# A bound on the row index of every expert gather

## The chip, the cores and the metric

The kernel runs on one core of a Trainium2 chip. The core has four compute engines that run side by side: TensorE (PE in the profile; its weight loads are PEld), VectorE (DVE), ScalarE (ACT) and GpSimd (POOL). SyncE (SP) starts plain DMA transfers, GpSimd starts the transfers that gather rows by an index, and 16 DMA engines carry out both. The metric is the device time of one execution in microseconds (us), as the median of repeated runs; lower is better.

## The reference

The program is two transformer blocks in a row on 256 tokens of width 1024. The part that matters here is the feed-forward layer of the first block, which runs twice (layers 0 and 1). Each token scores two sets of 128 sub-keys for 8 heads, takes the 16 best of each, combines them to 16 experts per head, and so picks 8 x 16 = 128 experts out of 128 x 128 = 16384. For each pick a row of `down` and a row of `up` (1024 numbers each) is fetched.

```python
def peer_ffn(h, w_q, sub_keys, down, up):
    ...
    def one_block(xb):
        n = xb.shape[0]
        q = (xb @ w_q).reshape(n, PEER_HEADS, 2, PEER_DHALF)
        s = jnp.einsum('thpk,pnk->thpn', q, sub_keys).astype(jnp.float32)
        s_top, i_top = lax.top_k(s, PEER_TOPK)
        cand_s = s_top[:, :, 0, :, None] + s_top[:, :, 1, None, :]
        cand_i = i_top[:, :, 0, :, None] * PEER_NKEYS + i_top[:, :, 1, None, :]
        best_s, best_pos = lax.top_k(cand_s.reshape(n, PEER_HEADS, -1), PEER_TOPK)
        idx = jnp.take_along_axis(cand_i.reshape(n, PEER_HEADS, -1), best_pos, axis=-1)
        gate = jax.nn.softmax(best_s, axis=-1)
        u = jnp.take(down, idx, axis=0)
        act = jax.nn.gelu(jnp.einsum('thkd,td->thk', u, xb))
        v = jnp.take(up, idx, axis=0)
        return jnp.einsum('thk,thkd->td', (gate * act).astype(v.dtype), v)
```

Both halves of an index lie between 0 and 127, so `idx` lies between 0 and 16383. The rest of the program (attention, pooling, a second block with a mixture of 32 experts) is not touched.

## The kernel before

Every engine has its own list of instructions, written out by hand, and the lists meet through semaphores. The host joins the four tables of the feed-forward layers to one table `experts` of 2 x 16384 = 32768 rows; a row holds one expert's `down` row and its `up` row, 2048 float32 numbers or 8 KB. VectorE computes the indices of layer `l` into `idx_all`, with 16384 times `l` added (L1463), so the largest possible index is 32767.

The tokens lie on the 128 partitions, in two tiles of 128. One gather (L696) fetches for one pick the 128 rows of the 128 tokens of a tile, one row into each partition: 128 x 8 KB = 1 MB (1,048,576 bytes). There are 128 picks x 2 tiles = 256 gathers in a layer and 512 in all, all issued by GpSimd, in order, in one loop that is its whole program. They go into eight slots (`gslot`): four in the memory `arena` and four in two places of the weight ring `ring`, which is why the profile shows two groups of gathers, 260 into `arena` and 252 into `ring`. At the start of a layer six slots are filled at once.

Each pair of gathers then passes through a fixed chain:

- VectorE waits for each gather to land and multiplies the `down` half by the token's input, with a sum (L1479, one instruction of 1024 columns per gather);
- ScalarE applies the gelu and the gate to the pair and writes two diagonal matrices (L894, L898, L903);
- TensorE multiplies each diagonal matrix by the `up` half, two matmuls of 512 columns per gather and eight records per pair in the profile (L2348), adds them up in PSUM, and counts the semaphore `up_used` up by one.

GpSimd waits for `up_used` before it issues the next pair into the two slots that came free. Between the pairs TensorE computes the queries of later picks (L2012) and VectorE their top 16; the indices of a later stretch are announced by `idx_ready`, on which GpSimd also waits every 32 gathers.

Of the kernel before, what the change touches and what calls it, by code (L numbers as in the profile page):

```python
# [34 lines left out]
EXPERTS = 16384  # L35
# [66 lines left out]
def query_no(l, s):  # L102

    return 9 * l + s + 2
# [42 lines left out]
def place_of(n):  # L147

    return n % EARLY_SLOTS if n < 2 * EARLY_SLOTS else (n - EARLY_SLOTS) % GSLOTS


def users(place, n):

    return [m for m in range(n) if place_of(m) == place]


def slot_free(l, n):

    return GROUPS * l + users(place_of(n), n)[-1] // PER + 1
# [67 lines left out]
def program(nc, a, out):  # L227

    ctx = ExitStack()
    with ctx:  # L230
# [99 lines left out]
        idx_all = pe_(NT, PICKS).bitcast(U32)  # L330
# [34 lines left out]
        def dealt(name, c, k=KT):  # L365

            chunks = DEALT[name]
            at = k * sum(n for _, n in chunks[:c])
            return a[name][:, at:at + k * chunks[c][1]].rearrange("p (k n) -> p k n", k=k)
# [83 lines left out]
        def slot(i):  # L453

            _, k, n = loads[i].shape
            return ring[:, slots[i], 0:k * n].rearrange("p (k n) -> p k n", k=k)
# [6 lines left out]
        def gslot(l, n):  # L463

            k = place_of(n)
            if k < 4:
                return G_arena[:, k]
            return ring[:, lent[l][(k - 4) // 2], 2 * D * (k % 2):2 * D * (k % 2) + 2 * D]
# [205 lines left out]
        @block.gpsimd  # L674
        def _(pool):
            for l in range(2):
                for n in range(PICKS * NT):
                    t, at = n // PICKS, n % PICKS
                    if n == 0:
                        pool.wait_ge(S["idx_ready"], 9 * l + 1)  # L680
                    elif n == HEAD:
                        pool.wait_ge(S["idx_ready"], 9 * l + 2)
                    elif n % (2 * HEAD) == 0:
                        pool.wait_ge(S["idx_ready"], 9 * l + n // (2 * HEAD) + 2)
                    if users(place_of(n), n):
                        if n % PER == 0:
                            pool.wait_ge(S["up_used"], slot_free(l, n))
                    elif n == 4 and l == 0:
                        pool.wait_ge(S["pout1"], 4)
                    elif n == 2 * EARLY_SLOTS:  # L690
                        pool.wait_ge(S["pq"], query_no(l, QUERY.index((0, 1))))
                    elif n == 0:
                        pool.wait_ge(S["modp"], 4 + 18 + 2 * l)
                        if l:
                            pool.wait_ge(S["up_used"], GROUPS * l)
                    pool.indirect_dma_start(  # L696
                        out=gslot(l, n), out_offset=None, in_=a["experts"],
                        in_offset=bass.IndirectOffsetOnAxis(ap=idx_all[:, t, at:at + 1], axis=0)).then_inc(
                        S[f"gathered{place_of(n)}"], 16)


# [2143 lines left out]
```

## Time and profile before

| | |
|---|---|
| time, median of 3 runs | 2358.07 us (2356.71 to 2358.24) |
| span of the profiled execution, first to last instruction | 2356.5 us |
| PE busy | 2048.2 us (87%) |
| VectorE busy | 1155.2 us (49%) |
| ScalarE busy | 647.4 us (27%) |
| GpSimd busy | 601.8 us (26%) |
| gathers | 512, from 208.50 us to about 1580 us |

The profile is of an execution of its own. Its device time is not given apart from its span, so the span stands for it: 2356.5 us lies 0.2 us under the fastest timed run and 1.6 us under the median, and these 0.2 to 1.7 us are what lies around the span. Busy shares are averages over stages that have different limits: the first 208 us prepare, the two gather stages follow (with a break of some 60 us between the layers), and the last 776 us are the second block. A gather's busy time on GpSimd is the time in which its descriptors are made, not the time in which its bytes move.

### The profile page before, as it was taken

The page shows a single profiled execution, that of the slowest core. Times are in us where ns is not written, and L with a number is a line of the kernel's source. Part 1 is how long each engine was busy: PE and PEld are TensorE (multiplying, and loading weights), DVE is VectorE, ACT ScalarE, POOL GpSimd, SP SyncE. Part 2 cuts the span into 40 slices and gives each one's busy share as a digit, 9 for nine tenths or more (in the row PEclk, how much of TensorE's full clock was granted, in tenths as well). Part 3 has the DMA queues.
Part 4 walks back from the last instruction along what each step waited for, and adds up shares of the span by engine and source line. Part 5 has one row for each costly group of instructions (what it writes and reads, how often), then busy time and mean ns, then how long its engine had stood idle before and what let it go on. Part 6 is the DMA issues. An engine that isn't in the chain of part 4 may idle for free.

```text
span 2356.5 us, 21481 instructions
## 1 busy us (share of the span) xinstructions
PE 2048.2 (87%) x7609; PEld 981.8 (42%) x7609; DVE 1155.2 (49%) x2857; ACT 647.4 (27%) x1813; POOL 601.8 (26%) x516
## 2 busy tenths in 40 slices
PE   7999998777777888998777777779999999999998
PEld 3455664232323336664223223334445544444443
DVE  2335766676667556766676667544534311111111
ACT  2242333332333222333332333332432210000001
POOL 0001344444444431344444444430000000000000
PEclk9999999999999998999999999999999999999999
DMA  9696999999999987999999999996313399999996
GB/s 391 252 423 246 407 417 420 420 416 422 406 420 413 409 347 293 406 420 421 421 420 417 412 421 412 407 396 262 119 57 135 160 402 427 428 426 428 427 427 262
DMA packets 98201, 860.93 MB, mean 365 GB/s; under 512 B 11406, under 2 KB 11534, under 8 KB 12844
## 3 DMA queue, kind: packets, MB, share of 16 engines
q0 software_dynamic: 73728, 536.90, 55.3%
q1 hardware_dynamic: 24364, 322.62, 32.9%
q8 instruction: 62, 1.02, 0.2%
q14 instruction: 47, 0.39, 0.0%
HBM read 858.44 MB, written 1.05 MB: 365 GB/s over the span
## 4 chain that ended last, share of the span: by engine, by line
PE 55%; DMA 29%; DVE 7%; ACT 4%; issue 3%; POOL 2%; POOLq 0%; SPq 0%; DVEq 0%; ACTq 0%
DMA arena<-in_experts,arena 16%; PE bank L2348 16%; PE bank L2012 15%; DMA ring<-in_experts,arena 9%; PE bank L2699 9%; PE bank L2745 4%; PE bank L2709 2%; PE bank L2116 2%; DVE arena L1479 2%; DMA arena<-in_w_up 2%; ACT arena L903 2%; POOL arena L696 1%; PE bank L2128 1%; POOL ring L696 1%; DVE ring L1479 1%
## 5 line engine op out<-in xcount | busy, mean ns | idle before, releaser
L2348 PE MATMUL bank<-arena 128*128 128x512 f32 x1040 | 486.3, 612 | 128.6 <-ACT arena L903 128.6
L2348 PE MATMUL bank<-ring,arena 128*128 128x512 f32 x1008 | 472.1, 612 | 116.5 <-ACT arena L903 116.4
L696 POOL DMA_INDIRECT arena<-in_experts,arena x260 | 299.8, 1153 | 638.2 <-PE bank L2348 331.7
L1479 DVE SCALAR_TENSOR_TENSOR arena<-arena,h 128x1024 f32<-128x1024 f32 x260 | 318.7, 1226 | 231.1 <-DMA arena<-in_experts,arena 230.1
L1479 DVE SCALAR_TENSOR_TENSOR ring<-ring,h 128x1024 f32<-128x1024 f32 x252 | 308.9, 1226 | 217.0 <-DMA ring<-in_experts,arena 216.4
L696 POOL DMA_INDIRECT ring<-in_experts,arena x252 | 301.8, 1198 | 329.5 <-PE bank L2348 288.4
L2348 PEld LDWEIGHTS bank<-arena 128*128 128x128 f32 x1040 | 191.2, 193 | 401.6 <-ACT arena L903 201.4
L2348 PEld LDWEIGHTS bank<-ring,arena 128*128 128x128 f32 x1008 | 185.5, 193 | 384.2 <-ACT arena L903 193.9
L894 ACT ACTIVATE arena<-arena 128x2 f32<-128x2 f32 x256 | 52.1, 203 | 838.5 <-DVE arena L1479 456.1
L2699 PE MATMUL bank<-ring,arena 128*64 128x512 f32 x768 | 223.4, 592 | 2.0 <-ACT arena L1096 1.2
L903 ACT ACTIVATE arena<-const,arena 128x128 f32<-128x128 f32 x512 | 177.6, 394 | 8.4
L2012 PE MATMUL bank<-ring,hT 128*128 128x512 f32 (+2 forms) x416 | 172.9, 572 | 6.3 <-DVE arena L1746 4.8
L1971 DVE TENSOR_TENSOR arena<-arena,bank 128x512 f32<-128x512 f32 x16 | 11.0, 688 | 307.4 <-PE bank L2699 307.4
L2699 PEld LDWEIGHTS bank<-ring,arena 128*64 128x64 f32 x768 | 71.6, 137 | 146.2 <-issue 144.8
L2012 PEld LDWEIGHTS bank<-hT,ring 128*128 128x128 f32 x1024 | 123.7, 195 | 20.9 <-issue 20.9
L2012 PE MATMUL bank<-hT,ring 128*128 128x128 f32 x1024 | 125.2, 279 | 1.6 <-ACT hT L840 1.6
L898 ACT ACTIVATE arena<-arena 128x1 f32<-128x1 f32 x512 | 122.9, 287 | 8.4
L2745 PE MATMUL bank<-ring,arena 128*64 128x512 f32 x256 | 113.3, 595 | 9.1 <-DVE arena L1973 9.1
L2012 PEld LDWEIGHTS bank<-ring,hT 128*128 128x128 f32 x416 | 78.7, 193 | 93.3 <-issue 84.0
L2745 PE MATMUL bank<-arena 128*64 128x512 f32 x256 | 113.3, 595 | 0.0
L2699 PE MATMUL bank<-arena 128*64 128x512 f32 x256 | 112.8, 593 | 0.0
L1096 ACT ACTIVATE arena<-bank 128x512 f32<-128x512 f32 x32 | 17.4, 595 | 211.5 <-PE bank L2012 211.5
(430 smaller groups left out, 1811.8 us busy)
## 6 DMA issues: line engine op xcount, KB each, us to landing
ring<-in_w_gate SPq DMA_DIRECT2D x32, 2048.0 KB, 14.8
ring<-in_mod_w SPq DMA_DIRECT2D x20, 2048.0 KB, 11.8
arena<-in_w_up SPq DMA_DIRECT2D x16, 2048.0 KB, 20.9
arena<-in_w_down SPq DMA_DIRECT2D x16, 2048.0 KB, 15.8
ring<-in_w_up SPq DMA_DIRECT2D x16, 2048.0 KB, 16.4
ring<-in_w_down SPq DMA_DIRECT2D x16, 2048.0 KB, 11.5
ring<-in_w_in SPq DMA_DIRECT2D x9, 2048.0 KB, 7.3
ring<-in_peer_w_q SPq DMA_DIRECT2D x8, 2048.0 KB, 12.3
```

Of the source, the lines that this page charges most:

```text
L696: pool.indirect_dma_start(out=gslot(l, n), out_offset=None, in_=a["experts"], in_offset=bass.IndirectOffsetOnAxis(ap=idx_all[:, t, at:at + ...
L894: link(act_.activation(part, part, ACT.Gelu_apprx_tanh))
L898: ins = act_.activation(act[:, t, k:k + 1], act[:, t, k:k + 1], ACT.Copy, scale=gate[:, t, k:k + 1])
L903: ins = act_.activation(diag[:, PER * (j % 2) + k], ident, ACT.Copy, scale=act[:, t, at + k:at + k + 1])
L1479: ins = v.scalar_tensor_tensor(out=row, in0=row, scalar=1.0, in1=h[:, t], op0=ALU.mult, op1=ALU.mult, accum_out=act[:, t, HEAD * hh + k:HE ...
L2012: ins = pe.matmul(dst, lhsT, rhs, start=i == 0, stop=i == len(pairs) - 1)
L2116: ins = pe.matmul(bank[IN_BANK[k]][:, 0:n], tile(hT[:, q], k % 2), slot(i)[:, q], start=q == 0, stop=q == KT - 1)
L2128: ins = pe.matmul(bank[7][32 * j:32 * j + 32, :], cwin[:, 2 * j + k, 31 - r:63 - r], slot(i)[:, 2 * j + k], start=r == 0 and k == 0, stop= ...
L2348: ins = pe.matmul(bank[2 * t + c][:, :], diag[:, PER * (j % 2) + k], row[:, 512 * c:512 * c + 512], start=j % (GROUPS // NT) == 0 and k == ...
L2699: ins = pe.matmul(bank[2 + j][CAP * k:CAP * k + CAP, :], xs[:, q, CAP * k:CAP * k + CAP], w_k[3 * k + j][:, q], start=q == 0, stop=q == KT ...
L2709: ins = pe.matmul(bank[4 + 2 * t + c][:, :], selT[:, t], ysb[:, c], start=i == 0, stop=i == PAIRS - 1, skip_group_check=True)
L2745: ins = pe.matmul(bank[c][CAP * k:CAP * k + CAP, :], hsel[:, f, CAP * k:CAP * k + CAP], w_k[3 * k + 2][:, f, 512 * c:512 * c + 512], start ...
```

## The change

Each gather gets two more arguments: the last row of the table, 2 x 16384 - 1 = 32767, as a bound on its indices, and `oob_is_err=False`, by which a row whose index lies above the bound is skipped and is no error.

```diff
                     pool.indirect_dma_start(
                         out=gslot(l, n), out_offset=None, in_=a["experts"],
-                        in_offset=bass.IndirectOffsetOnAxis(ap=idx_all[:, t, at:at + 1], axis=0)).then_inc(
+                        in_offset=bass.IndirectOffsetOnAxis(ap=idx_all[:, t, at:at + 1], axis=0),
+                        bounds_check=2 * EXPERTS - 1, oob_is_err=False).then_inc(
                         S[f"gathered{place_of(n)}"], 16)
```

The built program has the same instructions in the same order on every engine, but for GpSimd. There a register move that loads the number 32767 stands in front of each of the 512 gathers; where the gather waited for a semaphore, the move now waits for it; and the gather carries the register as one more operand. The line numbers after the change are greater by one from L699 on.

## Rows read from the trace of the kernel before

**Rows 1.** Page, parts 1 to 4: span, busy shares, 40 slices, queues, chain
```profile
span 2356.5 us, 21481 instructions
...
PE 2048.2 (87%) x7609; PEld 981.8 (42%) x7609; DVE 1155.2 (49%) x2857; ACT 647.4 (27%) x1813; POOL 601.8 (26%) x516
...
POOL 0001344444444431344444444430000000000000
...
DMA  9696999999999987999999999996313399999996
...
q0 software_dynamic: 73728, 536.90, 55.3%
q1 hardware_dynamic: 24364, 322.62, 32.9%
q8 instruction: 62, 1.02, 0.2%
q14 instruction: 47, 0.39, 0.0%
...
DMA arena<-in_experts,arena 16%; PE bank L2348 16%; PE bank L2012 15%; DMA ring<-in_experts,arena 9%; PE bank L2699 9%; PE bank L2745 4%; PE bank L2709 2%; PE bank L2116 2%; DVE arena L1479 2%; DMA arena<-in_w_up 2%; ACT arena L903 2%; POOL arena L696 1%; PE bank L2128 1%; POOL ring L696 1%; DVE ring L1479 1%
```

**Rows 2.** Busy time by stretch, of the gather stages; the header names the columns
```profile
core 0: us, PE busy (x) PEld busy (x) DVE busy (x) ACT busy (x) POOL busy (x), PEclk, DMA share, GB/s
...
300.00:600.00 300.00, 246.66 (x724) 115.45 (x723) 202.92 (x495) 97.22 (x321) 141.26 (x121) 0.99 1.01 419
1000.00:1300.00 300.00, 247.51 (x729) 116.11 (x727) 201.14 (x497) 96.28 (x320) 138.08 (x121) 0.99 1.01 420
600.00:625.00 25.00, 21.48 (x44) 8.59 (x45) 14.48 (x27) 10.00 (x29) 11.60 (x10) 0.93 0.97 386
750.00:775.00 25.00, 21.18 (x45) 8.79 (x44) 17.35 (x34) 11.33 (x31) 11.57 (x9) 0.93 0.97 392
775.00:800.00 25.00, 20.00 (x45) 7.84 (x43) 15.01 (x27) 7.34 (x27) 12.61 (x12) 1.00 0.99 405
...
950.00:975.00 25.00, 25.00 (x132) 17.11 (x132) 18.32 (x63) 10.75 (x30) 11.75 (x11) 1.00 1.00 398
1300.00:1325.00 25.00, 19.93 (x40) 7.86 (x40) 16.84 (x31) 9.54 (x29) 12.62 (x11) 0.93 1.00 398
1450.00:1475.00 25.00, 19.91 (x45) 8.19 (x44) 17.97 (x40) 11.16 (x30) 12.37 (x10) 0.99 1.00 403
1475.00:1500.00 25.00, 19.99 (x42) 7.98 (x41) 12.66 (x23) 8.80 (x29) 12.40 (x10) 0.94 0.97 387
```

**Rows 3.** Line 696, the gathers: duration, waits before them, time to landing
```profile
L696 POOL DMA_INDIRECT arena<-in_experts,arena x260: 935/941/1963, 208.5 to 1568.3; - x130
L696 POOL DMA_INDIRECT ring<-in_experts,arena x252: 935/941/1965, 214.2 to 1563.3; - x126
...
  PE bank L2348: 620.1, 248
...
  issue: 80.1, 260
...
  DVE arena L1479: 230.1, 227
  DVE ring L1479: 216.4, 222
...
DMA to landing us min/median/max: 5.6/10.7/16.8
```

**Rows 4.** Timeline of GpSimd, steady stretch of layer 0: start, duration, idle before
```profile
401.22 0.94 POOL L696 DMA_INDIRECT arena<-in_experts,arena  x1 [2.21 <-PE bank L2348]
402.46 1.45 POOL L696 DMA_INDIRECT arena<-in_experts,arena  x1 [0.30 <-issue]
```

**Rows 5.** Timeline of GpSimd, first gathers of layer 1 and first refill
```profile
920.54 0.94 POOL L696 DMA_INDIRECT arena<-in_experts,arena  x1 [57.66 <-DVE arena L1463]
...
926.77 1.48 POOL L696 DMA_INDIRECT ring<-in_experts,arena  x1 [0.30 <-issue]
939.37 0.94 POOL L696 DMA_INDIRECT arena<-in_experts,arena  x1 [11.12 <-PE bank L2348]
```

**Rows 6.** Timeline of GpSimd, the four small instructions at the program's start
```profile
0.25 0.10 POOL L2840 MEMSET const-float32-0.0<- 128x1 f32 x1 [0.25 <-issue]
0.28 0.11 POOL L2840 MEMSET const-float32-1.0<- 128x1 f32 x1
0.30 0.11 POOL L2840 MEMSET const-bfloat16-1.0<- 128x1 bf16 x1
0.33 0.12 POOL L2840 MEMSET const-uint8-127<- 128x1 uint8 x1
```

## The prediction

> **What bounds the kernel now.** I read the page first, for where gathers matter at all; then busy time by stretch, for what limits the gather stages; then line 696, for what a gather costs GpSimd and how early it is issued; and last GpSimd's timeline, for what one more instruction there would push back.
>
> The page says that the program moves 536.90 MB through the queue of the gathers, which holds 55.3% of the DMA engines' whole span, and that transfers of gathered rows make up the largest part of the chain that ended last, 16% into `arena` and 9% into `ring` [rows 1]. GpSimd is busy for 26% of the span, and that is all in two stages, slices 5 to 14 and 16 to 27; nothing else in the program is GpSimd's, so the change can act only there [rows 1].
>
> In the stretches those shares become a limit. From 300 to 600 us and from 1000 to 1300 us the DMA share is 1.01, at 419 and 420 GB/s: all 16 engines always have a packet [rows 2]. In 300 us 121 gathers are issued, one per 300 / 121 = 2.48 us; 1,048,576 bytes at 419 GB/s take 2.50 us, so the pace of the stage is that of the bytes. GpSimd is busy 141.26 us for those 121 gathers, 1.17 us each, and the idle time that it spends between the two of a pair is 0.30 us [rows 2, 4]. That is 1.47 us of work for each 2.48 us, and a slack of 1.01 us per gather. The other side of it is GpSimd's wait for TensorE to free slots: 620.1 us over the program [rows 3].
>
> How early a gather is issued is read from its time to landing: 5.6 us at the quickest, 10.7 us in the median [rows 3]. The quickest ones meet an almost empty queue, so the median gather spends 5.1 us behind earlier ones. That is the reserve: a gather issued 1 us later lands at the same moment, as long as the queue ahead of it has not run dry. Where it does run dry, VectorE's multiply waits for the rows (446.5 us in all over both groups) [rows 3], and ScalarE and TensorE wait behind it.
>
> **The change part by part.** No row is skipped: the largest index is 127 x 128 + 127 + 16384 = 32767, the bound itself. So the bytes, the 128 rows of each gather and the slots stay, and three things are left to cost.
>
> *The register move.* It stands in front of each gather on GpSimd, 512 times, and takes over the wait, so it runs after the slot is free and lies in the way of the gather. The trace of before has no register move in it. Its cost is at least nothing and at most 0.30 us, the whole gap in which GpSimd gets from one gather to the next [rows 4]. The nearest rows are the four small instructions at the start, which begin 0.25, 0.28, 0.30 and 0.33 us into the span, 0.03 us apart [rows 6]. I take 0.03 us. The 512 new instructions must also be fetched: 1.41 MB were for 21481 instructions [rows 1], 66 bytes each, so 34 KB more, or 0.08 us at 419 GB/s.
>
> *The check in the gather's own work.* The trace holds no bounded gather. The undisturbed gather takes 0.935 us at the least and 0.941 us in the median for 128 rows [rows 3], 7.3 ns a row, in which an index is read, made an address and written into descriptors. A bounded form could be cheaper, by at most those 0.935 us. From above the nearest row is the same 0.935 us: a form that walks the list of indices once more for the check. A compare per row is a small part of what is done for the row now, so I take a quarter of it, 0.23 us; the quarter is my choice, and the two ends stay for the range. Together the change adds x = 0.26 us to each gather, between -0.94 and 0.97 (0.03 + 0.94).
>
> *What of x reaches the end.* Inside the steady stage nothing: 1.47 + 0.26 = 1.73 us of work fit into 2.48 us, and the second gather of a pair, which comes 2x = 0.52 us later, has a reserve of 5.1 us. The cover is the queue of earlier gathers on the DMA engines. Behind a delayed gather on GpSimd there are only more gathers, and the engine that would wait next is VectorE at L1479. Where the cover is gone, x is paid in full, and from then on the stage is late by it. Such places can be counted. Two are the starts of the layers: at 920.54 us the first gather of layer 1 meets an empty queue, six are issued up to 926.77 us, and the next waits until 939.37 us for TensorE [rows 5]; layer 0 starts alike. Seven more are the stretches of 25 us, away from the starts, in which the rate falls to between 386 and 405 GB/s: TensorE was held up by other work, gave slots back late, and the queue was short [rows 2]. I count one x for each, nine in all: 9 x 0.26 = 2.3 us. At the start of a layer TensorE is also busy with queries, so this counts too much rather than too little.
>
> The sum: the profiled span of 2356.5 us becomes 2358.8 us [rows 1]; the median lies 1.6 us above that span, so the time is 2360.4 us, which I round to 2360.5. A change within 0.2%, 4.7 us, is about what a measurement of this kernel can't tell from none; nine places reach 4.7 us at x = 0.52 us.
>
> **A rule weighed against the row.** The undisturbed gather takes 0.935 us for 128 rows [rows 3], and with 128 steps as long as those between the smallest instructions, 0.08 / 3 = 0.027 us [rows 6], it would take 3.4 us: the gather of before doesn't treat its rows one command at a time. The Trainium skill (GPSIMD Engine Reference, section 7, Performance pitfalls for Q7 kernels) warns of many small read commands, say one per gather index: about 102 cycles each, not overlapped with the one before. At the 1.2 GHz that the skill gives GpSimd (Trainium Kernel Development and Optimization, NeuronCore Architecture) my estimate from that page is 10.9 us a gather, and the time some 5060 us longer than now. The rule speaks against the change if the bounded form goes to its indices singly; what it says of the unbounded form is excluded by 0.935 us.
>
> **The rivals.**
>
> *The check costs more than half a generation, but less than the slack* (x from 0.52 to 1.01 us). For it speaks that the form with a skip may walk the list once more: x = 0.97. Then 9 x 0.97 = 8.7 us are lost at the dry places, 2366.8 us in all. GpSimd would then work 2.44 of each 2.48 us, and as single gathers already take up to 1.965 us [rows 3], its queue could hardly be refilled after a dry place; I allow twice the loss, up to 2376.
>
> *GpSimd becomes the bound* (x above 1.01 us). This is the case on the other side. GpSimd's work alone then sets the pace, and each 0.1 us beyond the slack costs 512 x 0.1 = 51 us. A form that walks the list twice more, x = 1.90, makes a gather cost 3.37 us: 512 x (3.37 - 2.48) = 456 us, 2814 in all. Against it: the check needs nothing that the walk doesn't already read.
>
> *The bounded form takes its indices one by one.* With the step of 0.027 us per index, 3.4 us are added to 1.47: 512 x (4.87 - 2.48) = 1224 us, 3582 in all. The page named above would make it worse.
>
> *The rows travel in smaller packets.* The 73728 packets of the gathers' queue are 512 x 128 rows in one piece and 16 more per gather [rows 1]. Per MB that queue took 0.553 x 16 x 2356.5 / 536.90 = 38.8 us of an engine with 137 packets, SyncE's took 38.5 us with 76 [rows 1], so a packet costs some 6 ns beyond its bytes. Cut into four, the rows would cost 3 x 65536 x 6 ns / 16 = 74 us, 2432 in all. Nothing in the profile speaks for it.
>
> *The bounded form is cheaper.* Even if it cost nothing, the bytes still set the pace, and only the nine places would gain: 9 x 0.94 = 8.5 us, 2349.6.
>
> *Rows are skipped after all*, say the last one, if the bound were read as exclusive: one row of 32768, some two of the 65536 fetched. No time can be seen in that.
>
> **How the numbers follow.** My forecast, x between about -0.2 and 0.52: 70%, 2356 to 2363 us. The last rival lies inside it and gets 1% more. The larger check 9%, GpSimd as the bound 12%, index by index 2%, smaller packets 2%, cheaper 4%. That makes 4% faster by over 0.2%, 71% within it, and 25% slower (9 + 12 + 2 + 2). The range takes in the forecast, the larger check with some room for GpSimd as the bound by a hair, and most of the cheaper form: 2352 to 2385. What is left out is nearly all of the three dear cases, 16%, and some 2% below.
>
> **What would show it.** In the profile after: 512 gathers at L696 with an undisturbed duration of 0.94 + 0.23 = 1.17 us, each pair's gap still near 0.30 us plus 0.03; 73728 packets and 536.90 MB in the gathers' queue; DMA share 1.0 and 419 GB/s from 300 to 600 us; GpSimd's wait for L2348 shorter by about 512 x 0.26 = 130 us, from 620 to some 490 us, and the median time to landing still near 10 us. The prediction is wrong if the undisturbed duration is above 1.9 us, if GpSimd no longer waits for TensorE in the steady stretch, or if the DMA share there falls below 1.

## The result and the profile after

The changed kernel takes 2362.68 us (median of 8 runs, 2357.45 to 2366.17); the kernel before took 2357.18 us beside it (8 runs, 2354.96 to 2358.5). The ratio is 1.0021, with a 95% interval from 1.0012 to 1.0031: 5.0 us slower (2.8 to 7.3). The forecast was 2360.5 us; the result lies inside both ranges, though near the upper end of the narrow one (2356 to 2363), and by its ratio just beyond the line of 0.2% that the prediction drew between "no change" and "slower". The profiled execution of after has a span of 2361.1 us, 4.6 us more than the one of before [rows 1].

The first view is the page of after: the span, the busy shares, the gathers' queue, and from the costliest groups the two groups of gathers (busy us, mean ns of one, and idle us before them with what ended most of it).

```profile
span 2361.1 us, 21993 instructions
...
PE 2054.2 (87%) x7609; PEld 984.9 (42%) x7609; DVE 1155.5 (49%) x2857; ACT 647.3 (27%) x1813; POOL 568.2 (24%) x516
...
q0 software_dynamic: 73728, 536.90, 55.3%
...
L696 POOL DMA_INDIRECT arena<-in_experts,arena x260 | 288.2, 1109 | 662.3 <-PE bank L2349 339.7
...
L696 POOL DMA_INDIRECT ring<-in_experts,arena x252 | 279.8, 1110 | 344.6 <-PE bank L2349 301.0
```

The same two groups on the page of before:

```profile
L696 POOL DMA_INDIRECT arena<-in_experts,arena x260 | 299.8, 1153 | 638.2 <-PE bank L2348 331.7
...
L696 POOL DMA_INDIRECT ring<-in_experts,arena x252 | 301.8, 1198 | 329.5 <-PE bank L2348 288.4
```

The 512 new instructions are the moves (21993 - 21481). The queue still holds 73728 packets and 536.90 MB: no row is skipped, and none travels in smaller pieces. The surprise is GpSimd: it is busy for 568.2 us, where 601.8 us stood before [rows 1], though each gather has got more to do. Line 696 after, which answers to [rows 3]:

```profile
L696 POOLq MOVE  x512: 29/29/35, 211.9 to 1572.9; - x171
L696 POOL DMA_INDIRECT arena<-in_experts,arena x260: 984/990/2038, 212.8 to 1574.4; - x130
L696 POOL DMA_INDIRECT ring<-in_experts,arena x252: 984/990/2027, 218.1 to 1569.4; - x126
...
  PE bank L2349: 640.7, 232
...
  DVE ring L1480: 218.3, 221
...
DMA to landing us min/median/max: 5.6/10.2/15.8
```

The move takes 29 ns, as forecast. The undisturbed gather takes 0.984 us where it took 0.935: the check of 128 indices against the bound costs 0.05 us. The steady stages, which answer to the second and third line of [rows 2], move as many bytes as before, and all 16 DMA engines are still full:

```profile
300.00:600.00 300.00, 248.75 (x728) 116.40 (x727) 200.41 (x493) 95.87 (x316) 134.59 (x120) 0.99 1.01 419
1000.00:1300.00 300.00, 250.50 (x743) 118.61 (x741) 202.62 (x496) 96.66 (x318) 134.70 (x120) 0.99 1.01 419
```

So 0.03 + 0.05 = 0.08 us is all that the durations show, and nine times that is 0.7 us, not 5. The chain that ended last shows the rest. Before, between TensorE's last matmul on a pair of slots and the gather that refills the first of them (start us, us, what):

```profile
472.56 3.71 PE bank L2348 x8
476.28 0.26 issue
476.54 0.94 POOL arena L696
477.48 0.30 issue
```

After, at the corresponding place:

```profile
476.78 3.71 PE bank L2349 x8
480.49 0.02 issue
480.52 0.03 POOLq L696
480.55 0.51 issue
481.06 0.03 POOLq L696
481.08 0.19 issue
481.27 0.99 POOL arena L696
482.26 0.31 issue
```

From the matmul's end to the start of the gather it took 0.26 us before (476.54 - 476.28) and takes 0.78 us now (481.27 - 480.49). The move runs 0.02 us after the release; then come 0.51 us in which nothing is recorded, the move of the pair's second gather, and another 0.19 us. The second gather loses nothing more: its move and what follows it lie beside the first gather's generation, and the gap between the two is still 0.30 us, as in [rows 4]. After:

```profile
400.59 0.99 POOL L696 DMA_INDIRECT arena<-in_experts,arena  x1 [2.67 <-PE bank L2349]
401.89 1.09 POOL L696 DMA_INDIRECT arena<-in_experts,arena  x1 [0.30 <-issue]
```

With the check, the refill of a pair is thus 0.52 + 0.05 = 0.57 us late. This takes the place of the prediction's x, which it put at 0.26; but the second gather of the pair is done only 0.57 + 0.05 us later, not 2x.

**The theories.** Theory C: the place of the wait costs 0.52 us. In the kernel before the gather itself waits, and what has to be done with it ahead of its execution is already done when the release comes. In the changed kernel the move waits, and the gather's way to the engine begins only behind it. The 0.51 us behind the move belong to that way and not to the wait: at the start of layer 0, where six gathers are issued without a wait for a slot, the moves of after start at 212.53, 213.09, 213.63 and 214.18 us, 0.54 to 0.56 us apart, well ahead of their gathers. Nine dry places would then give 9 x 0.57 = 5.1 us. The Trainium skill (Perfetto Trace Analysis, DMA Instruction — SWDGE (GPSIMD)) has such an order of steps: an instruction is decoded and pushed into the wait queue first, and its semaphores are satisfied after that. By that rule decode and push lie inside the wait when the wait is the gather's own; the trace agrees with 0.26 against 0.78 us; which of these steps fill the 0.51 us, no row shows.

Theories A and B are the rivals to C, and the first pair of profiles speaks for them: of the 4.6 us between the two spans, 4.3 are there before the first gather starts (208.5 and 212.8 us). A: TensorE runs slower in stretches of one execution than of the other, by chance. B: the change delays the preparation itself. Two such stretches can be seen. The first is in TensorE's timeline, before:

```profile
21.24 1.95 PE L2098 MATMUL bank<-const,h 128*128 128x128 f32 x16
```

and after:

```profile
22.15 3.65 PE L2099 MATMUL bank<-const,h 128*128 128x128 f32 x16
```

The same 16 matmuls take 3.65 us instead of 1.95. The trace of before has its first record of the granted clock at 20.3 us and that of after at 28.0 us, both of 1.00 (2.4 GHz); ahead of the first record the views print 1.00 too, but nothing is recorded. What the lower level (0.50, 1.2 GHz) makes of these matmuls is recorded in bound_error, a run further down; its busy time from 15.2 to 25.5 us and, below it, these matmuls in its timeline:

```profile
15.20:25.50 10.30, 8.60 (x40) 5.55 (x40) 2.17 (x7) 0.80 (x2) 0.00 (x0) 0.50 1.01 426
22.26 3.50 PE L2099 MATMUL bank<-const,h 128*128 128x128 f32 x16
```

So the first stretch fits a clock that rose later in after. The second is a stretch of 3.4 us in which the clock is recorded as 0.50 after and 1.00 before; in both, TensorE had idled for 2.13 us ahead of the group of matmuls that ran then. Busy time by stretch, first before, then after:

```profile
82.60:86.00 3.40, 3.40 (x10) 1.49 (x9) 0.28 (x3) 3.02 (x9) 0.00 (x0) 1.00 0.49 207
```

```profile
82.60:86.00 3.40, 3.40 (x5) 1.35 (x4) 2.15 (x4) 1.14 (x3) 0.00 (x0) 0.50 1.04 448
```

### The profile page after: what moved, and what is told of

It reads as the page before. It is cut to its first block, busy times and chain, and to the rows that moved or that the text cites. A ratio compares the mean times of both kernels' runs of the same rounds, so it can differ in the third digit from the quotient of the medians.

```text
span 2361.1 us, 21993 instructions
## 1 busy us (share of the span) xinstructions
PE 2054.2 (87%) x7609; PEld 984.9 (42%) x7609; DVE 1155.5 (49%) x2857; ACT 647.3 (27%) x1813; POOL 568.2 (24%) x516
## 3 DMA queue, kind: packets, MB, share of 16 engines
q0 software_dynamic: 73728, 536.90, 55.3%
## 4 chain that ended last, share of the span: by engine, by line
PE 53%; DMA 28%; DVE 8%; ACT 4%; issue 4%; POOL 2%; POOLq 0%; SPq 0%; DVEq 0%; ACTq 0%
DMA arena<-in_experts,arena 21%; PE bank L2349 14%; PE bank L2013 14%; PE bank L2700 9%; DMA ring<-in_experts,arena 5%; PE bank L2746 5%; DVE arena L1480 3%; PE bank L2710 2%; PE bank L2117 2%; POOL arena L696 2%; ACT arena L904 2%; PE bank L2129 1%; DMA arena<-in_w_up 1%; PE bank L2643 1%; DVE ring L1480 1%
## 5 line engine op out<-in xcount | busy, mean ns | idle before, releaser
L2349 PE MATMUL bank<-arena 128*128 128x512 f32 x1040 | 491.6, 618 | 129.9 <-ACT arena L904 129.8
L696 POOL DMA_INDIRECT arena<-in_experts,arena x260 | 288.2, 1109 | 662.3 <-PE bank L2349 339.7
L696 POOL DMA_INDIRECT ring<-in_experts,arena x252 | 279.8, 1110 | 344.6 <-PE bank L2349 301.0
```

The source lines that it names most:

```text
L696: pool.indirect_dma_start(out=gslot(l, n), out_offset=None, in_=a["experts"], in_offset=bass.IndirectOffsetOnAxis(ap=idx_all[:, t, at:at + ...
L2349: ins = pe.matmul(bank[2 * t + c][:, :], diag[:, PER * (j % 2) + k], row[:, 512 * c:512 * c + 512], start=j % (GROUPS // NT) == 0 and k == ...
```

## The experiments

**The two kernels once more.** Both were timed again, and profiled twice more, to see which part of the first pair's difference comes back.

> The kernel before, unchanged, against itself: a control. Profile of after: a gather costs GpSimd 0.049 us more when undisturbed (0.984 for 0.935 us) and its register move 0.029 us, so x = 0.08 us, while the span is 4.6 us longer, and 4.3 of these 4.6 us are already there when the first gather of all is issued (212.76 for 208.50 us). Theory A (the 4 us are TensorE's clock, which rose at 28.0 us for 20.3 us in that execution and has nothing to do with gathers): ratio 1.000, but the first gather of this profile lies anywhere from 207 to 214 us. Theory B (the change itself makes the preparation later): ratio 1.000 and the first gather at 208.5 within 0.5 us.

> The changed kernel once more, on the same chip as the control. Theory A (only x = 0.08 us at some nine places is the change's, and the rest is clock): ratio 1.0003 (+0.7 us), and the first gather anywhere from 207 to 214 us. Theory B (the change costs some 5 us by a way other than the gathers' own time): ratio 1.002 (+5 us) again, first gather near 212.8 us.

> One more profile of the kernel before, to see by stage how far executions of one program differ. Where waits stand on the gathers, three profiles and the one with moves ahead had the first gather at 208.5 to 210.2 us, layer 0 (first packet to last) at 658.8 to 660.8 us, the break at 46.6 to 47.8, layer 1 at 657.0 to 658.1; expected inside these or at most 1 us beside.

> One more profile of the changed kernel. Where waits stand in front, four profiles had the first gather at 209.3 to 212.8 us, layer 0 at 659.9 to 660.9, the break at 48.0 to 48.2, layer 1 at 656.8 to 658.4 us. Theory C (each dry place pays 0.57 us): the break 0.5 us longer than before again, layer 0 by about 0.5 to 2 us; the first gather later by 0.5 us plus whatever TensorE's clock does in the preparation.

Measured: before_again 2357.98 us, ratio 1.0004 [0.9996, 1.0013]; after_again 2361.68 us, ratio 1.0017 [1.0008, 1.0026], which is 4.0 us. The one execution of before_look took 2357.77 us, that of after_look 2362.85 us. The first gather of after starts at 212.8, 209.3 and 209.6 us in three profiles, that of before at 208.5, 210.2 and 210.3 us: the 4.3 us were that one execution's. In after_look the 16 matmuls took 3.38 us again (its first clock record is at 25.1 us), but the stretch at 82.6 us had its full clock, and its first gather is not late; in after_again both were as before. So B falls, and A is no part of what comes back each time, which lies in the gather stages (table below). Whether A's stretches are chance is not settled: of all profiles here, only work_4 and skip_quarter show the low clock near 82.6 us again, and a first gather as late as 212.9 and 212.5 us; both have instructions between the wait and the gather, but five others that have them do not show it.

**The bound without a move behind the wait.** First the register is loaded once, ahead of the loops; then 512 times as in the change, but ahead of the waits, at the top of the loop's body.

```diff
+            last_row = pool.to_reg(2 * EXPERTS - 1)
             for l in range(2):
...
-                        bounds_check=2 * EXPERTS - 1, oob_is_err=False).then_inc(
+                        bounds_check=last_row, oob_is_err=False).then_inc(
```

> The bound stays on every gather, but its register is loaded once, so 511 of the 512 register moves are gone. x falls from 0.08 to 0.05 us; undisturbed gather 0.984 us as after. Theory A: ratio 1.0002 (+0.45 us). Theory B: if the added instructions in GpSimd's program do it, ratio 1.000 and first gather at 208.5 us; if the bounded gather does it, 1.002.

```diff
                     t, at = n // PICKS, n % PICKS
+                    last_row = pool.to_reg(2 * EXPERTS - 1)
...
-                        bounds_check=2 * EXPERTS - 1, oob_is_err=False).then_inc(
+                        bounds_check=last_row, oob_is_err=False).then_inc(
```

> The changed kernel with all its 512 register moves and all its bounds, but each move stands before the wait, so the wait is the gather's own again. Theory C: released gathers start 0.27 us after TensorE's last matmul, undisturbed gather 0.984 us, x = 0.05 us or little more, ratio 1.0002 (within 1.0010). Rival (moves cost by being there, as instructions to fetch and run): ratio 1.0017 as after.

Measured: one_register 2359.24 us, ratio 1.0006 [0.9997, 1.0014]; moves_ahead 2358.53 us, ratio 1.0002 [0.9993, 1.0011]. The chain of one_register:

```profile
493.76 3.71 PE bank L2350 x8
497.48 0.26 issue
497.73 0.99 POOL arena L697
```

and the timeline of moves_ahead, where TensorE is done at 406.50 + 3.70 = 410.20 us:

```profile
406.50 3.70 PE L2350 MATMUL bank<-ring,arena 128*128 128x512 f32 x8 [1.27 <-ACT arena L905]
...
410.48 0.99 POOL L697 DMA_INDIRECT ring<-in_experts,arena  x1 [2.16 <-PE bank L2350]
```

The gather takes its 0.99 us with the bound, but starts 0.26 and 0.28 us after the release again, and the loss can no longer be measured. Neither the bound nor 512 moves cost the 4 to 5 us; the moves do so only where they take over the wait and the gather stands behind them.

**The wait without the bound.** The kernel before, with an empty instruction in front of each gather. Where the gather had a wait, the empty instruction has it now; the profile shows 253 of those, and the others leave no row.

```diff
+                    pool.nop(nofuse=True)
                     pool.indirect_dma_start(
```

> No bound and no register move: each wait for a slot stands as an instruction of its own in front of its gather. Theory C (new; A and B were too coarse): what costs is that the wait no longer stands on the gather. Released gathers start 0.27 us after TensorE's last matmul where the wait is the gather's own, and 0.79 us where a register move holds it; the 0.52 us are the gather's way to the engine, which begins only after the wait. C expects 0.75 to 0.80 us here, and nine dry places x 0.52 us = 4.7 us: ratio 1.002 (1.001 to 1.003), as after. Rival (the bounded gather or the moves themselves cost): start after 0.27 us and ratio 1.000.

Measured: 2361.97 us, ratio 1.0016 [1.0007, 1.0025]. Its chain:

```profile
481.24 3.71 PE bank L2349 x8
484.95 0.02 issue
484.98 0.02 POOLq L696
484.99 0.72 issue
485.71 0.94 POOL arena L697
```

The gather is that of before (0.94 us), it starts 0.76 us after the release, and the time rises by 3.8 us with no bound and no register in the program. Together with moves_ahead this shows C from both sides: the single times of moves_ahead are 2356.17 to 2361.40 us, those of wait_apart, taken beside them, 2360.34 to 2363.18.

**The form of the bound.** Once with the bound, but an index above it counted as an error; once with only the flag, without a bound.

```diff
-                        bounds_check=2 * EXPERTS - 1, oob_is_err=False).then_inc(
+                        bounds_check=2 * EXPERTS - 1).then_inc(
```

> The bound with its register move, but a row above it is an error and not skipped. If the longer gather comes from comparing with the bound, the undisturbed gather takes 0.984 us as after; if it comes from the skip, 0.935 us as before. No index exceeds the bound. Theory A: ratio 1.0001 to 1.0003; theory B: 1.002.

```diff
-                        bounds_check=2 * EXPERTS - 1, oob_is_err=False).then_inc(
+                        oob_is_err=False).then_inc(
```

> No bound, only the flag by which a row out of bounds is skipped. There is no register, so no register move. Undisturbed gather 0.935 us and release to start 0.27 us, as before, if the 0.05 us come from comparing with the register; 0.984 us if they come from the way in which skips are prepared.

Measured: bound_error 2360.84 us, ratio 1.0016 [1.0008, 1.0025]; flag_only 2357.33 us in one run. In bound_error the move holds the wait as in the change. First bound_error's gather, then that of flag_only:

```profile
L696 POOL DMA_INDIRECT arena<-in_experts,arena x260: 997/1003/2052, 209.9 to 1571.0; - x130
L696 POOL DMA_INDIRECT arena<-in_experts,arena x260: 932/942/1989, 210.1 to 1567.9; - x130
```

The 0.05 us come from the bound: with the flag alone the gather takes 0.932 us at the least. Skipping adds nothing to them; the form that reports an error takes 0.013 us more than the one that skips.

**How much work the stage hides.** The kernel before, with four or seven chained memsets of GpSimd ahead of each gather (each writes 48 unused columns of `stat` and waits for the one before).

```diff
+            spend = Chain(pool, S["in_c"])
+            spend.n = 16
...
+                    for _ in range(4):
+                        spend(pool.memset(stat[:, 16:64], 0.0))
                     pool.indirect_dma_start(
```

> The kernel before with four small memsets, one after another through a semaphore, in front of every gather: more time on GpSimd per gather, whose size the profile gives (I expect 0.15 to 0.25 us each, so x = 0.6 to 1.0 us). The wait for the slot stands on the first memset. Theory of the prediction: nine places pay x, 5 to 9 us, ratio 1.002 to 1.004, and DMA share 1.0 in the steady stretch, as long as x stays under the slack of 1.01 us. Rival (the slack is far smaller than counted): over 20 us, ratio above 1.009.

> Seven such memsets, x = 1.0 to 1.75 us, on the far side of the slack. Theory of the prediction: GpSimd is the bound, 512 x (x - 1.01) us, with x = 1.4 us some 200 us, ratio near 1.085; GpSimd's wait for TensorE goes to nothing in the steady stretch. Rival (the queue still hides it): ratio under 1.01.

Measured: work_4 2366.52 us, ratio 1.0026 [1.0015, 1.0037]; work_7 2442.13 us, ratio 1.035 [1.0334, 1.0366]. GpSimd's timeline gives what a gather now costs there; first work_4, then work_7:

```profile
412.63 0.74 POOL L699 MEMSET stat<- 128x48 f32 x4
413.64 1.48 POOL L700 DMA_INDIRECT ring<-in_experts,arena  x1 [0.27 <-POOL stat L699]
```

```profile
415.12 1.33 POOL L699 MEMSET stat<- 128x48 f32 x7
416.72 0.94 POOL L700 DMA_INDIRECT arena<-in_experts,arena  x1 [0.27 <-POOL stat L699]
```

The busy time by stretch, work_4 and work_7:

```profile
300.00:600.00 300.00, 248.94 (x728) 116.53 (x728) 201.27 (x493) 95.91 (x317) 230.15 (x600) 0.99 1.01 418
```

```profile
300.00:600.00 300.00, 241.10 (x693) 113.10 (x692) 186.59 (x456) 89.83 (x295) 228.31 (x891) 0.97 0.99 388
```

Four memsets with the gap and the mean gather of work_4 (689.2 us for 512) are 0.74 + 0.27 + 1.35 = 2.36 us a gather, 0.89 more than the 1.47 of before and still below 2.48: the bytes go on at 418 GB/s (415 from 1000 to 1300 us), and the loss is 6.1 us (3.5 to 8.7; between the medians 8.5), where 9 x 0.89 = 8.0 would be due. Seven give 1.33 + 0.27 + 1.06 = 2.66 us, 0.18 above the pace: 512 x 0.18 = 92 us, measured 83 (82.5 by the ratio), and the rate falls to 388 GB/s. The memsets came out dearer or cheaper than the expectations assumed, so the sizes written there are off; worked out from their measured cost, the small loss below the slack holds, and the threshold lies between 0.89 and 2.66 - 1.47 = 1.19 us, which takes in the 1.01 of the prediction.

**Rows that are really skipped.** The bound of the changed kernel is lowered so that a quarter of layer 1's part of the table lies above it.

```diff
-                        bounds_check=2 * EXPERTS - 1, oob_is_err=False).then_inc(
+                        bounds_check=EXPERTS + 3 * EXPERTS // 4 - 1, oob_is_err=False).then_inc(
```

> The bound set so low that it excludes a quarter of layer 1's table (rows from 16384 + 12288 = 28672 on); layer 0 is untouched. Skipped rows are left out of the computation: their slots keep the rows that lay there before. It tests whether the bytes set the pace of the stage, and that nothing was skipped in the change itself. Theory (bytes): layer 1's stage moves about a quarter less, its pace falls from 2.54 us per gather to the next bound, TensorE with 247.5 us busy for 121 gathers, 2.05 us, so some 256 x 0.5 = 125 us less, time near 2235 us; the gathers' queue holds some 67 MB less. Rival (a skipped row still costs the DMA engines or GpSimd as much as a fetched one): time stays near 2362 us.

Measured: 2312.2 us, ratio to the kernel before 0.9809 [0.9791, 0.9828], so 45 us less than before and some 50 less than the change, where 125 were expected. The queue and the stretch in layer 1:

```profile
q0 software_dynamic: 73728, 479.36, 52.6%
```

```profile
1000.00:1300.00 300.00, 264.79 (x777) 123.81 (x775) 219.78 (x531) 106.91 (x352) 178.07 (x130) 1.00 0.95 355
```

A skipped row takes its bytes out of the queue (57.54 MB less, or 7028 rows, 21% of layer 1's 32768 and not a quarter), but not its packet. In the change neither number moved, so nothing was skipped there. The gathers of layer 1 are issued every 300 / 130 = 2.31 us instead of 2.48 us, with the DMA engines at 0.95 and TensorE busy for 264.8 of 300 us. The fetched rows' packets were also longer in the mean (348 ns against 315), though not in the median (309 and 313 ns). What limits the layer then was not tried further and stays open.

**All profiles side by side.** Start of the first gather, start of the last, and what lies between, from line 696 or 697 of each profile; the second column is the time from TensorE's release to the gather's start, as the median of the 214 to 221 releases of a profile before which GpSimd sat idle for over 1.5 us (single ones above, read to 0.01 us, are up to 0.02 us beside it).

| kernel | release to gather | first, last gather start | between |
|---|---|---|---|
| before | 0.27 us | 208.5, 1568.3 us | 1359.8 us |
| before_again | 0.27 | 210.2, 1568.9 | 1358.7 |
| before_look | 0.27 | 210.3, 1568.1 | 1357.8 |
| flag_only | 0.27 | 210.1, 1567.9 | 1357.8 |
| one_register | 0.27 | 210.2, 1568.9 | 1358.7 |
| moves_ahead | 0.27 | 208.5, 1568.6 | 1360.1 |
| after | 0.79 | 212.8, 1574.4 | 1361.6 |
| after_again | 0.79 | 209.3, 1569.6 | 1360.3 |
| after_look | 0.79 | 209.6, 1573.0 | 1363.4 |
| bound_error | 0.80 | 209.9, 1571.0 | 1361.1 |
| wait_apart | 0.78 | 210.8, 1572.3 | 1361.5 |

The upper six have a mean of 1358.8 us, the lower five 1361.6, and the groups don't overlap, though their nearest members (1360.1 and 1360.3) lie only 0.2 us apart. That is 2.8 us between the gathers. The first gather itself, which waits for its indices, starts 0.28 us after VectorE's instruction that writes them (L1463 in before) in the upper six and 0.93 to 0.94 us after it in the lower five, 0.65 us more. Together that is 3.4 us, or six times 0.57 us.

## Why the prediction was right, and which term was wrong

**The mechanism held in the main.** The bytes set the pace (419 GB/s, DMA share 1.01 before and after), an addition to GpSimd's work is hidden in the steady stages, and of more than 200 refills that come 0.57 us late only some 5 us reach the end. work_4 and work_7 show both sides of the slack. The time came out inside the ranges, but the added 5.0 us are twice the 2.3 of the forecast: x was put too low, and the places where it is paid were counted too high, so the nearness of 2360.5 to 2362.68 is in part luck.

**The register move was mis-sized.** The prediction took 0.03 us and at most 0.30 us. The move does last 0.029 us, but it delays the gather by 0.52 us, beyond the upper bound. That bound came from the gap between the two gathers of a pair [rows 4], and there nothing waits. The working asked how long the new instruction takes and that it "takes over the wait"; it did not ask what the gather had been doing while it waited itself. No row of before shows that time.

**The check was mis-sized the other way**: 0.05 us instead of 0.23. It is neither a second walk of the list nor free. The undisturbed bounded gather of 0.984 us also excludes the form that goes to its indices singly; what the Trainium skill (GPSIMD Engine Reference, section 7, Performance pitfalls for Q7 kernels) warns of does not happen here.

**The sum.** x is 0.57 us instead of 0.26, so nine places would give 5.1 us instead of 2.3. Timed were 5.0 (2.8 to 7.3) and 4.0 us (1.9 to 6.1); the traces show 3.4 us, six times x. The 0.6 to 1.6 us between the traces' sum and the times lie inside the uncertainty; whether they are a further cost, or theory A's low clock in some of the timed runs, is not settled. x fell into the band of the first rival (0.52 to 1.01 us), but not by its mechanism, and its price of 8.7 us and more was not paid.

**The count of nine does not hold place by place.** In four of its seven stretches the DMA share is 0.99 or 1.00 [rows 2], so there the queue had not run dry. By the packets of the kernel before, fewer than four of the 16 engines were at work for 0.3 us or longer only before the first refill of each layer (4.7 us from 228.8 us, 2.8 us from 938.2 us), in the break between the layers and at 606.8 us (0.3 us). With the start of layer 0 these are five places, not nine. And with the starts of all gathers laid side by side, each counted from its profile's first, the lower five profiles of the table fall behind the upper six by 2.0 us in the first 72 gathers of layer 0 and by 1.8 us in the first 80 of layer 1, while over the rest of the layers they win 0.3 and 0.6 us back (means, each uncertain by 0.4 to 0.7 us); six of the seven stretches lie in these rests. So the delay is paid near the starts of the layers, there more than once, and not at the stretches that were counted; why the first 70 to 80 gathers cost more than the start and the first refill stays open.

**What was to be seen after.** The packets, the bytes, the DMA share, the rate and the landing time (10.2 us) came as foretold. The pair's gap stayed at 0.30 us and did not grow by the 0.03 of the move. The undisturbed gather is 0.984 us and not 1.17. GpSimd's wait for TensorE was to fall from 620 to about 490 us; it rose to 640.7. Its work grew by 0.05 us a gather where the gather is undisturbed, but fewer gathers are long, and the mean fell from 1.153 and 1.198 us to 1.109 and 1.110.

**The rivals that end far off** (GpSimd as the bound, indices one by one, smaller packets) did not come, by 0.984 us and 73728 packets.

**Two small readings.** GpSimd's first stage on the page is slices 4 to 15, not 5 to 14, and in each later run the time lies 1.8 us above the span of its profile, not 1.6; neither moves the forecast by more than 0.2 us.

## What to carry to other kernels

An instruction of 0.02 to 0.03 us that took over the wait of a gather on GpSimd cost 0.5 us here, because the gather's way to its engine then began only after the release (plain transfers and other engines were not tried): leave the wait on the gather itself, and load what it needs into a register once, or ahead of the wait. When a diff adds an operand to an instruction, look in the built order for what stands between the wait and the instruction now; the price is read from the release to the start, not from the length of the new rows. In a stage that is bound by bytes such a delay was paid some six to nine times over, mostly near the starts of the layers, and not at each of the 256 pairs. Before counting a stretch as dry, look at its DMA share: a lower rate at a share of 1.00 is not an empty queue.

## What was not expected of the hardware

- The same 0.5 us shift makes the gathers themselves shorter. In wait_apart, whose gathers have no bound, the means are 1.055 and 1.062 us (before_again: 1.162 and 1.191), while the shortest is 0.932 us in both; with the bound but no shift (one_register) they are 1.205 and 1.219. So the shift does it. What lengthens the long ones is not shown: in before, VectorE's multiply (L1479) lies beside 0.62 us of a long gather and 0.36 us of a short one, but in wait_apart beside 0.45 and 0.50 us.
- A skipped row still leaves a packet, of 4 bytes and 9 ns; the queue's count of 73728 stays the same with 7028 rows left out.
- Executions of one kernel differ before the first gather: the same 16 matmuls took 3.65, 1.95 and 3.38 us in three profiles of after, whose first clock records (1.00, 2.4 GHz) are at 28.0, 20.5 and 25.1 us, and one of the three had a stretch of 3.4 us at 0.50 (1.2 GHz). Their first gathers started up to 3.5 us apart (209.3 to 212.8 us). In the first two spans, of before and after, 4.3 of the 4.6 us between them came from there.
